# Six tiles of the first input product made in eight depth steps between the modulation blocks

### What does this kernel compute?

```python
for layer in range(DEPTH):
    shift, scale, gate = jnp.split(s_lat @ w_mod[layer] + b_mod[layer], 3, axis=-1)
    shift_c, scale_c, gate_c = jnp.split(s_ctx @ w_mod[layer] + b_mod[layer], 3, axis=-1)
    x_in = x * (1.0 + scale[:, None, :]) + shift[:, None, :]
    c_in = h_ctx * (1.0 + scale_c) + shift_c
    ...
# _even_mixer, layer 0: h = x_in, hc = c_in, 256 tokens each, depth 2048
p = h @ w_in
pc = hc @ w_in
# columns of p: conv 3 x 1024, q 512, kv 512, rope 64, gate 2048
```

### Which lines change?

Six columns of tiles (the last of q, four of kv, and the one with rope) are no longer ordinary tiles: both streams' 49 become 43. Their weights are loaded once, in eight depth steps of 768 KB, behind every second modulation block, into three buffers. A step is 72 matmuls for both streams; they are dealt out behind the block's product and behind its columns, one step late, into six of the eight PSUM banks; the blocks keep one bank for rows and one for columns. The stream x's five results go to DRAM and come back when ctx's heads are done. GpSimd's units are dealt out anew over the tiles that are left.

```diff
-A_TILES = 49
+A_TILES, EARLY = 49, 6
...
+    if _n == A_TILES:
+        _b -= EARLY
     FIRST[_name] = (_b, _n)
     _b += _n
 TILES = _b
+A_END = FIRST["ac_out"][0]
...
-    first = max(0, min(q, 97) - 7)
-    working = max(0, q - 97) - sum(97 < p <= q for p in PAUSED)
-    return min(POOL_UNITS, first + 18 * working // 25)
+    first = max(0, min(q, A_END - 1))
+    working = max(0, q - A_END + 1) - sum(A_END - 1 < p <= q for p in PAUSED)
+    return min(POOL_UNITS, first + 19 * working // 25)
...
-               for n in ("ac_out", "ax_out", "cc_in", "c_out", "s_out2", "s_out3"))
+               for n in ("ac_out", "ax_out", "cc_in", "c_out", "s_out2", "s_out3")) and q > max(GEMV_COLS_AT)
...
+        early_raw = [S[:, 5632:7168], S[:, 4096:5632], E[:, 0:1536]]
+        early_low = [rounded["S"][:, 5632:7168], rounded["S"][:, 4096:5632], rounded["E"][:, 0:1536]]
+        early_up = [rounded["S"][:, 1536:3072], rounded["E"][:, 2048:3584]]
+        early_kept = S[:, 0:5 * SEQ]
...
                 sp.dma_start(wide(b % 4), mod_w[0][:, :, j * BW:(j + 1) * BW]).then_inc(first_full[b % 4], 16)
+                if b % 2:
+                    p = b // 2
+                    if p >= 3:
+                        sp.wait_ge(early_done, p - 2)
+                    sp.dma_start(early(early_raw[p % 3]), w_view(io["a_w_in"][0])[:, 2 * p:2 * p + 2, o_kv - P:o_kv - P + EARLY * P])\
+                        .then_inc(early_full[p % 3], 16)
...
+                elif h == 0:
+                    sp.wait_ge(early_tile, EARLY)
+                else:
                     sp.wait_ge(x_stored, 16 * X_PIECES)
...
             for s, phase in enumerate(("ac_in", "ax_in")):
-                for j in range(A_TILES):
-                    if j < 4:
-                        col = o_kv + j * P
-                    elif j == 4:
-                        col = o_r
-                    elif j < 9:
-                        col = o_q + (j - 5) * P
+                for j in range(EARLY, A_TILES):
+                    if j < 9:
+                        col = o_q + (j - EARLY) * P
...
+            def early_upper(p):
+
+                act.wait_ge(early_full[p % 3], 16 * (p // 3 + 1))
+                if p >= 2:
+                    act.wait_ge(early_done, p - 1)
+                act.activation(early_up[p % 2], early_raw[p % 3], ACT.Copy).then_inc(early_hi, 1)
+
             for b in range(SHIFT_SCALE):
+                if b % 2 == 0 and b:
+                    round_input(b // 2 - 1)
                 act.wait_ge(first_done, b + 1)
                 if b >= 2:
                     act.wait_ge(first_cols, b - 1)
-                act.activation(mod_rows[b % 2][:, 0:BW], G[2 * (b % 2)][:, 0:BW], ACT.Copy).then_inc(first_rows, 1)
-                if b % 2 and b >= 3:
-                    round_input(b // 2 - 1)
+                act.activation(mod_rows[b % 2][:, 0:BW], A[3][:, 0:BW], ACT.Copy).then_inc(first_rows, 1)
+                if b % 2:
+                    early_upper(b // 2)
+            round_input(7)
             upper(0)
-            round_input(7)
             upper(1)
+            for i in range(EARLY):
+                act.wait_ge(early_tile, i + 1)
+                bank, n = (G[0], G[1], G[2], G[3], A[0], A[1])[i], P if i < 5 else ROPE_D
+                dst = E[:, (3 + i) * SEQ:(4 + i) * SEQ] if i < 5 else krope[:, SEQ:T]
+                act.activation(dst, bank[0:n, 0:SEQ], ACT.Copy).then_inc(early_out, 1)
+                dst = early_kept[:, i * SEQ:(i + 1) * SEQ] if i < 5 else krope[:, 0:SEQ]
+                act.activation(dst, bank[0:n, SEQ:2 * SEQ], ACT.Copy).then_inc(early_out, 1)
+            act.wait_ge(early_out, 2 * EARLY)
+            act.dma_start(early_x, early_kept).then_inc(early_stored, 16)
...
+                    yield HEAD_AT + HEAD_PITCH * 7 + 8
+                    act.wait_ge(early_stored, 16)
+                    after_p("pkv7")
+                    act.dma_start(E[:, 3 * SEQ:8 * SEQ], early_x).then_inc(early_back, 16)
...
-                mod_store(0, b // 2 + 8 * (b % 2), three(A[2 + b % 2], 0), 2, first_used)
+                mod_store(0, b // 2 + 8 * (b % 2), three(A[2], 0), 2, first_used)
...
-                    if p:
-                        low_input(p - 1)
+                    v.wait_ge(early_hi, p + 1)
+                    v.tensor_tensor(early_low[p % 3], early_raw[p % 3], early_up[p % 2].bitcast(F32), ALU.subtract)\
+                        .then_inc(early_lo, 1)
+                    low_input(p)
             lower(0)
-            low_input(7)
             lower(1)
...
-                results_read(v, phase, 2, 3)
+                yield 15
+                if s:
+                    v.wait_ge(early_back, 16)
+                else:
+                    v.wait_ge(early_out, 2 * EARLY)
+                    v.wait_ge(early_stored, 16)
...
+            def early_step(p, *tiles):
+
+                if 0 in tiles:
+                    pe.wait_ge(early_lo, p + 1)
+                    pe.wait_ge(x_lo, X_STEPS["a_in"] + 2 * p + 2)
+                up, low = early(early_up[p % 2]), early(early_low[p % 3])
+                for i in tiles:
+                    bank = (G[0], G[1], G[2], G[3], A[0], A[1])[i]
+                    for s, (hi, lo) in enumerate(((HR256, HR2), (MR256, MR2))):
+                        for x in range(2):
+                            k = 2 * p + x
+                            wh, wl = up[:, x, i * P:(i + 1) * P], low[:, x, i * P:(i + 1) * P]
+                            for n_, (w, t) in enumerate(((wh, hi), (wh, lo), (wl, hi))):
+                                ins = pe.matmul(bank[:, s * SEQ:(s + 1) * SEQ], w, t[:, k, :], start=(s == 0 and k == 0 and n_ == 0),
+                                                stop=(k == KT - 1 and n_ == 2), skip_group_check=True)
+                    if p == 7:
+                        ins.then_inc(early_tile, 1)
+                if p < 7 and EARLY - 1 in tiles:
+                    ins.then_inc(early_done, 1)
+
             for b in range(SHIFT_SCALE):
                 pe.wait_ge(first_full[b % 4], 16 * (b // 4 + 1))
-                if b >= 2:
-                    pe.wait_ge(first_rows, b - 1)
+                if b:
+                    pe.wait_ge(first_rows, b)
                 for k in range(KT):
                     o = 32 * (k % 4)
-                    ins = pe.matmul(G[2 * (b % 2)][o:o + 32, 0:BW], act_all[:, 3 * k:3 * k + 32], wide(b % 4)[:, k, :],
+                    ins = pe.matmul(A[3][o:o + 32, 0:BW], act_all[:, 3 * k:3 * k + 32], wide(b % 4)[:, k, :],
                                     start=(k < 4), stop=(k >= KT - 4))
                 ins.then_inc(first_done, 1)
+                if b == 2:
+                    pe.wait_ge(x_c, KT)
+                p = (b - 2) // 2
+                if b >= 2:
+                    early_step(p, 3 * (b % 2))
                 pe.wait_ge(first_rows, b + 1)
-                if b >= 2:
-                    pe.wait_ge(first_used, b - 1)
-                grouped_columns(A[2 + b % 2], 0, mod_rows[b % 2], first_cols)
+                if b:
+                    pe.wait_ge(first_used, b)
+                grouped_columns(A[2], 0, mod_rows[b % 2], first_cols)
                 if b == 1:
                     pe.wait_ge(x_in, 32)
                     pe.wait_ge(par_c, 1)
@@ -2354,6 +2425,9 @@
                         for t in range(4):
                             ins = pe.transpose(A[k % 2][:, t * P:(t + 1) * P], xrow[:, t, k * P:(k + 1) * P], ident)
                         ins.then_inc(x_t, 1)
+                if b >= 2:
+                    early_step(p, 3 * (b % 2) + 1, 3 * (b % 2) + 2)
+            early_step(7, 0, 1, 2, 3, 4, 5)
...
-                        pe.wait_ge(first_rows, SHIFT_SCALE)
+                        pe.wait_ge(early_out, 2 * q + 2)
```

More of the change, by code:

```diff
@@ L447, in build @@
         A_heads = A_all[:, :].rearrange("p (h t) -> p h t", h=4)[:, :, 0:SEQ]
+        early_x = nc.dram_tensor("early_x", (P, 5 * SEQ), F32).ap()
         x_kept = nc.dram_tensor("x_kept", (P, KT * T), F32).ap()
@@ L496, in wide, with early @@
             return ring[:, b * KT * BW:(b + 1) * KT * BW].rearrange("p (k c) -> p k c", c=BW)
+        early_raw = [S[:, 5632:7168], S[:, 4096:5632], E[:, 0:1536]]
+        early_low = [rounded["S"][:, 5632:7168], rounded["S"][:, 4096:5632], rounded["E"][:, 0:1536]]
+        early_up = [rounded["S"][:, 1536:3072], rounded["E"][:, 2048:3584]]
+        early_kept = S[:, 0:5 * SEQ]
+        def early(b):
+            return b.rearrange("p (k c) -> p k c", k=2)
         def pool_unit(m):
@@ L562, in build @@
         norm_x = sem("norm_x")
+        early_full = [sem(f"early_full{i}") for i in range(3)]
+        early_hi, early_lo, early_done = sem("early_hi"), sem("early_lo"), sem("early_done")
+        early_tile, early_out = sem("early_tile"), sem("early_out")
+        early_stored, early_back = sem("early_stored"), sem("early_back")
         gate_used, gate1_used = sem("gate_used"), sem("gate1_used")
@@ L697, in _ @@
```

(77 more changed lines are left out.)

### Where does the old version spend its time?

One profiled execution on the slowest core, in us unless ns is written; L12 is line 12 of the kernel. 1 busy time (PEld: TensorE's weight loads), 2 busy tenths in 40 slices (PEclk: granted clock), 3 DMA queues, 4 the chain that ended last, 5 costly groups with the idle time before them and its releaser, 6 DMA issues.

```text
span 2823.5 us, 49284 instructions
## 1 busy us (share of the span) xinstructions
PE 2684.4 (95%) x21271; PEld 2448.9 (87%) x21271; DVE 1655.6 (59%) x1915; ACT 1205.1 (43%) x1422; POOL 1642.1 (58%) x874
## 2 busy tenths in 40 slices
PE   5699999989999999999999969999999899999999
PEld 3488888888888899989999958999889889998799
DVE  2344444554545557686666655765676557656763
ACT  0233444333343334454576354633454446434443
POOL 0047777997767699998556703064578450456520
PEclk9799999999999999999999979999999999999999
DMA  9999988998888997777555835755567656655565
GB/s 337 305 327 264 264 263 252 279 279 240 241 236 236 291 263 227 215 229 207 149 158 158 234 94 169 182 162 143 181 180 210 194 164 165 172 142 164 172 183 153
DMA packets 842264, 599.09 MB, mean 212 GB/s; under 512 B 22070, under 2 KB 764864, under 8 KB 841536
## 3 DMA queue, kind: packets, MB, share of 16 engines
q1 hardware_dynamic: 838224, 582.83, 71.5%
q10 hardware_dynamic: 3824, 13.11, 1.2%
HBM read 589.45 MB, written 6.29 MB: 211 GB/s over the span
## 4 chain that ended last, share of the span: by engine, by line
PE 75%; POOL 8%; DVE 7%; DMA 5%; ACT 2%; issue 1%; SPq 1%; POOLq 0%; DVEq 0%; ACTq 0%
PE G L2419 52%; POOL ring L828 5%; PE G L2438 4%; DMA ring<-in_w_mod_dram 3%; POOL mod_rows L836 2%; POOL ring L835 2%; PE A L2370 2%; DVE ring_r L1480 2%; PE A L2503 1%; PE A L2509 1%; PE A L2506 1%; PE G L2525 1%; PE A L2687 1%; PE A L2544 1%; PE G L2668 1%
## 5 line engine op out<-in xcount | busy, mean ns | idle before, releaser
L828 POOL TENSOR_SCALAR ring<-ring,act_in 128x512 f32<-128x512 f32 x448 | 948.1, 2127 | 1032.0 <-DMA ring<-in_w_ada_dram 801.5
L2419 PE MATMUL G<-H_r,ring_r 128*128 128x256 f32 x9008 | 1496.1, 286 | 35.2 <-DVE S_r L1469 20.3
L2419 PEld LDWEIGHTS G<-H_r,ring_r 128*128 128x128 f32 x9008 | 1306.6, 191 | 62.5 <-issue 44.4
L1480 DVE TENSOR_TENSOR ring_r<-ring,ring_r 128x2048 fp32r<-128x2048 f32 x346 | 834.3, 2413 | 295.8 <-ACT ring_r L869 294.9
L869 ACT ACTIVATE ring_r<-ring 128x2048 fp32r<-128x2048 f32 x346 | 661.9, 1913 | 421.0 <-PE G L2419 90.8
L2419 PE MATMUL G<-M_r,ring_r 128*128 128x256 f32 x4464 | 773.1, 284 | 2.8 <-DVE ring_r L1480 2.8
L2419 PEld LDWEIGHTS G<-M_r,ring_r 128*128 128x128 f32 x4464 | 634.6, 191 | 13.8 <-issue 9.9
L2419 PE MATMUL G<-S_r,ring_r 128*128 128x256 f32 x1536 | 436.7, 284 | 0.0
L836 POOL TENSOR_TENSOR mod_rows<-mod_rows,ring 128x512 f32<-128x512 f32 x196 | 325.4, 1660 | 15.4
L835 POOL TENSOR_TENSOR ring<-ring 128x512 f32<-128x512 f32 x196 | 323.4, 1650 | 16.3
L2419 PEld LDWEIGHTS G<-S_r,ring_r 128*128 128x128 f32 x1536 | 295.3, 192 | 0.1
(11 more groups left out here) (447 smaller groups left out, 2632.5 us busy)
## 6 DMA issues: line engine op xcount, KB each, us to landing
ring<-in_w_in_dram SPq DMA_DIRECT2D x120, 1024.0 KB, 5.7
ring<-in_a_w_in_dram SPq DMA_DIRECT2D x98, 1024.0 KB, 7.5
ring<-in_w_ada_dram SPq DMA_DIRECT2D x192, 512.0 KB, 6.2
const<-in_w_mod_dram SPq DMA_DIRECT2D x192, 256.0 KB, 4.9
ring<-in_c_w_in_dram SPq DMA_DIRECT2D x48, 1024.0 KB, 5.8
ring<-in_w_mod_dram SPq DMA_DIRECT2D x16, 2048.0 KB, 17.9
ring<-in_a_w_out_dram SPq DMA_DIRECT2D x32, 1024.0 KB, 6.2
ring<-in_w_out_dram SPq DMA_DIRECT2D x32, 1024.0 KB, 5.9
```

The costliest lines, as they stand in the source:

```text
L828: g.mark(pool.tensor_scalar(w[:, i, :], w[:, i, :], act_in[:, k, c:c + 1], None, ALU.mult))
L1480: v.tensor_tensor(w_low(tl), w_raw(tl), w_up(tl).bitcast(F32), ALU.subtract).then_inc(w_lo, 1)
L2419: ins = pe.matmul(G[tl.bank][:, 0:SEQ], w, x, start=(k == 0 and n_ == 0), stop=(k == KT - 1 and n_ == 2))
```

### What were the times without the change?

| | before |
|---|---|
| time, median of 3 | 2819.93 us |
| profiled execution, its own time | 2825.29 us |
| span of that execution | 2823.5 us |
| TensorE busy | 2684.4 us (95%) |
| VectorE, ScalarE, GpSimd busy | 59%, 43%, 58% |
| DMA | 599.09 MB, mean 212 GB/s |

### Faster or slower?

Change in run time: -1.5%.

| | before | after |
|---|---|---|
| time, median of 4 | 2820.53 us | 2779.81 us (2771.78 to 2785.08) |
| ratio, 95% interval | | 0.9853 (0.9829 to 0.9878) |
| profiled execution, its own time | 2825.29 us | 2779.19 us |
| span of that execution | 2823.5 us | 2777.3 us |

The change makes the kernel 40.7 us faster, about twice and a half the 16 us that were forecast. The two profiled executions lie 46.1 us apart; that of before took 4.8 us more than its median.

A forecast was written before the change was run, and what follows sets the result against it. The prediction took DMA to bound the old opening, TensorE the new opening and the product stage. Gain 70 us less loss 49 is 21, less 5 for GpSimd, giving 2804 us, 8 times in 10 between 2783 and 2827.

The forecast's parts named there:

- Limits of both stages: Old opening bound by DMA; new opening by TensorE, 7.2 us a block against DMA's 6.9; product stage behind it by TensorE.
- The opening's length: While the sixteen modulation blocks load: fourteen blocks from 60 us take 101 us, ordinary tiles start near 173 instead of 124, loss 49.
- The tile stages: In the product stage behind the opening, 12 of 98 tiles at 5.87 us leave, a gain of 70 us.
- GpSimd's 5 us: Taken back from the gain: GpSimd is 86% busy in 1000 to 1400 us, and 19 units in 25 tiles replace 18.
- The feared way out: Single result bank and VectorE's chain cost 18 us in the blocks, GpSimd's units 15 us: about 2832 us; slower had 0.19.

### Why was the prediction right in its way and too small?

**The main cause.** The gain comes from where the 576 matmuls run. Before, they took their full time in stages in which TensorE hardly rests (12.8 us idle of 845.2): 73.7 us of matmuls left them. In the opening they lengthen it by only 34.6 us, the extra loads of the six columns included. With the steps moved behind the blocks, the opening took 35.1 us more than with the steps between them, the tile stages took the same time to 1.4 us, and the kernel was back at 2816.72 us, 0.9985 of before (0.9971 to 0.9999).

The room in the opening was of two kinds. TensorE's waits for the blocks' weights fell from 22.2 us to 4.9 and those for ScalarE's copies of the rows from 8.0 to 1.0, 24.3 us together. The blocks' own matmuls became 13.3 us shorter, since they ran at a higher clock: products 45.2 to 34.4 us, columns 11.9 to 9.4. This split is read from the two traces; no run separates the two.

**Limits of both stages: right, but for the opening not by its reason.** The forecast had DMA as the limit of the old opening, TensorE as the limit of the new one and of the tile stages. The chain of the kernel after is TensorE alone from 60.20 to 141.86 us. With seven steps' products left out, DMA came back into the chain, and tiles started 10.1 us earlier. The forecast's reason was that a block takes TensorE 7.2 us and DMA 6.9. But a block and half a step are 2.49 MB, 7.2 us at the forecast's own 348 GB/s and 7.0 us at the measured 356, and TensorE took 6.8. It was the limit because its steps began late: the first block of the TensorE-bound stretch found weights that had landed 15 us before, at 45.0 us, and the last one weights that had landed 12.7 us before. So the two limits lay within 0.2 us a block of each other.

**The opening's length: the step that failed.** The forecast took 7.2 us for a block and counted fourteen of them from 60 us. That gave ordinary tiles at 173 us instead of 124.4, a loss of 49; the trace has them at 160.8, a loss of 36.4 between the same marks (34.6 by the ends of the first tiles, as the first tile of before ran at a low clock). Two sizes were off. A block without its share of products was estimated at 2.8 us at the full clock, from a mean of 3.6 over blocks of which nine had a product of 3.19 to 3.64 us, and the fastest six one of 1.93 to 1.94; it takes 1.86 + 0.34 = 2.20 us, and a whole block 6.8 instead of 7.2. Thirteen such blocks make 5 us. And the first depth step began at 52.5 us, not at 60: 7.5 us. The inputs were all turned at 48.0 us (46.70 + 1.30 on the chain), and so they were in the kernel before, where VectorE's last part of it started at 47.5 us and took 0.69:

```profile
L1491 DVE TENSOR_SCALAR X<-A x16: 691/692/692, 36.1 to 47.5; 128x512 f32<-128x512 f32 x16
```

The 60 us were the end of a window of 20 us. Against these, the last step took 10.25 us (150.54 to 160.79) instead of 8.8.

The Trainium skill, page TensorE: Matmul & The Clock Gate, Part 1, has a gate that passes half or all of the clock by how busy the array has lately been. The trace agrees: the block products on the chains of the starved openings took 3.35 to 3.69 us, in stretches where the clock was 0.50 to 0.65, and 1.86 us where products filled the gaps and it was 1.00.

**The tile stages: right, a little small.** The forecast took 12 tiles at 5.87 us out of them, 70 us; 73.7 us of matmuls left, and 2.9 us of TensorE's idle time besides. The 85.7 us by which the two stages shrank hold another 8.2 us that are no gain: 12 pairs of modulation units that now run in the first output stage.

**GpSimd's 5 us: right alone, not seen in the whole.** The forecast took back 5 us for the new dealing of its units, 19 to 25 tiles instead of 18. That dealing, put alone into the kernel before, cost 4 us (ratio 1.0020, 1.0007 to 1.0034). In the kernel after no such cost can be seen: the two tile stages shrank by all that left them and 3.8 us more, and what follows them took 4.9 us more, less than the 8.2 us that moved there. This is a subtraction of two profiles; no run has the kernel after with the old dealing.

So of the 30 us between the forecast gain of 16 and the 46.2 us between the profiles, 14.4 are the opening (49 against 34.6), 7.5 the tile stages (70 against 85.7 - 8.2) and 8.3 GpSimd's 5 us and what else follows the tile stages. The medians lie 40.7 us apart, since the profiled execution of before was a long one.

**The feared way out** was 1.3 us more in each block through the single bank and VectorE's chain, and 15 us through GpSimd's units. The blocks show nothing of the first: product, steps and columns follow each other with under 0.1 us between them. Only once, before the last step, TensorE waits, 1.8 us between 148.7 (145.74 plus the two tiles' 2.96) and 150.54. Of the 15 us nothing is left to see either, as said of GpSimd above.

### What carries over to other kernels?

Matmuls that are due later and need only what a DMA-bound stage makes anyway can be dealt out into its waits; the same steps placed behind the transfers brought next to nothing (ratio 0.9985). Price the stage by its new limit: set TensorE's time per transfer against the transfer's own, count from the moment at which the added work can begin and by how far the loads are ahead then, and take TensorE's time from blocks at the full clock. A starved engine's busy time is too long: the same block products took 45.2 us in the old opening and 34.4 in the new one, where the clock was 1.00 from 60 us on. Work that the reordering pushes over a stage's end (here 8.2 us) has to be taken out of the stage's gain before the gain is believed.

### What was unexpected of the hardware?

DMA and a TensorE without pauses ran side by side in the opening with no loss: 354 to 357 GB/s from 60 to 120 us, against 348 in the starved opening, with TensorE busy for 19.9 us of 20. The Trainium skill, page DMA: Bandwidth & Descriptors, section Where 436 GB/s comes from, gives about 358 GB/s as the HBM limit of a core. The rate of 354 to 357 lies just under it, but as a limit the trace does not bear it out: between 20 and 40 us the kernel after moved 380 GB/s.

```profile
20.00:40.00 20.00, 13.89 (x96) 8.43 (x96) 3.67 (x8) 2.14 (x3) 0.00 (x0) 1.00 1.05 380
```

The half clock was nearly free in the old opening: it stretched many a block's product from 1.86 to about 3.5 us, and the chain still ran through DMA up to the last block. And the kernel after scatters more from run to run, 13.3 us over its four executions (mean clock 0.977 to 0.984, the fastest at the highest), against 3.0 us for the four of before in the same comparison; in the later comparison of 19 executions before scattered by 11.7 us, so the narrow 3.0 was chance in part.
